# Splitting the PSUM evictions of attention head 0 between ScalarE and VectorE by item, and moving them between the two heads' work

## What was changed

Head 0's copy of an odd item stays on VectorE and that of an even item goes to ScalarE. On both engines it stands between the two heads' work on the next item: after the scan of head 0 and ahead of that of head 1 on VectorE, after the sigmoids of head 0 and ahead of those of head 1 on ScalarE. Head 1's copy stays where it was. Nothing is changed on TensorE or GpSimd, and no buffer or semaphore is added.

```diff
+    def on_dve(i, e):
+
+        return e == 0 and i % 2 == 1
+
...
 # ScalarE
                 for i in range(N + 2):
                     if i < N:
-                        for e in range(2):
-                            taking(i, e)
-                            keeping(i, e)
+                        taking(i, 0)
+                        keeping(i, 0)
+                    if 0 <= i - 1 < N and not on_dve(i - 1, 0):
+                        take(i - 1, 0)
+                    if i < N:
+                        taking(i, 1)
+                        keeping(i, 1)
                     if 0 <= i - 1 < N:
                         take(i - 1, 1)
                     for turn in range(TURNS - 1):
...
 # VectorE
                 for i in range(N + 1):
                     if i < N:
                         walk(i, 0)
+                    if 0 <= i - 1 < N and on_dve(i - 1, 0):
+                        take(i - 1, 0)
+                    if i < N:
                         walk(i, 1)
-                    if 0 <= i - 1 < N:
-                        take(i - 1, 0)
                     for turn in range(TURNS - 1):
                         if last_item[turn] + 5 == i:
                             sums(turn)
```

## The computation

```python
def sb_block(q, k, v, q_pos, k_pos):
    z = jnp.einsum('bqhd,bkhd->bhqk', q, k) * (SB_HEAD_DIM ** -0.5)
    earlier = k_pos[None, :] < q_pos[:, None]
    log_keep = jnp.where(earlier, jax.nn.log_sigmoid(-z), 0.0)
    log_w = jax.nn.log_sigmoid(z) + lax.cumsum(log_keep, axis=3, reverse=True) - log_keep
    a = jnp.where(earlier, jnp.exp(log_w), 0.0)
    return jnp.einsum('bhqk,bkhd->bqhd', a, v)
...
ob = stick_breaking(qb, k_all, v_all, past + jnp.arange(t), jnp.arange(past + t))
```

## Baseline

| | |
|---|---|
| time, median of 3 runs | 3637.36 us (3636.29 to 3638.62) |
| profiled execution: time, span | 3636.29 us, 3634.5 us |
| busy over the span: PE, DVE, ACT, POOL | 88%, 38%, 25%, 22% |
| granted TensorE clock, mean | 0.943 of full speed |
| copies into `AT` (VectorE, ScalarE) | 164 and 164 |
| first and last of these copies start at | 1650.5 us, 2175.7 us |

### Profiler output for the unedited kernel

The page is one execution under the profiler, slowest core; times in us unless marked ns, Lnnn a source line. Parts: engine busy times, 40 slices in busy tenths (PEclk is TensorE's granted clock), DMA queues, the critical chain, the costliest instruction groups (busy, mean ns, idle before and its releaser), DMA issues. The chain is left out here.

```text
span 3634.5 us, 59791 instructions
## 1 busy us (share of the span) xinstructions
PE 3195.7 (88%) x22007; PEld 2102.1 (58%) x22008; DVE 1364.3 (38%) x2646; ACT 900.5 (25%) x1913; POOL 798.1 (22%) x826
## 2 busy tenths in 40 slices
PE   7999999899688888887989988995899999899950
PEld 3454454577477777774555554553666666566630
DVE  2303112131155665656889883224111111011126
ACT  1111111111111111115778772221111111011111
POOL 0000000000133333325777660000000000000024
PEclk9999999999889999997999999997999999999985
DMA  8121222101113222221000022335667768936358
GB/s 319 64 83 60 71 81 81 50 34 48 39 48 113 75 99 89 75 97 40 25 13 16 10 96 96 115 115 197 237 255 264 270 229 336 377 131 239 134 169 300
DMA packets 240665, 471.51 MB, mean 130 GB/s; under 512 B 20298, under 2 KB 79378, under 8 KB 240546
## 3 DMA queue, kind: packets, MB, share of 16 engines
q1 hardware_dynamic: 185224, 345.67, 26.9%
q10 hardware_dynamic: 43548, 85.72, 6.5%
q0 software_dynamic: 11776, 38.58, 3.2%
HBM read 354.76 MB, written 115.15 MB: 129 GB/s over the span
## 5 line engine op out<-in xcount | busy, mean ns | idle before, releaser
L601 PE MATMUL p_pm<-hT,w_in 128*128 128x512 f32 (+1 forms) x1600 | 569.4, 517 | 9.7 <-issue 8.1
L601 PEld LDWEIGHTS p_pm<-hT,w_in 128*128 128x128 f32 x1600 | 304.7, 191 | 269.0 <-issue 242.0
L1756 POOL TENSOR_TENSOR a_A<-a_prod,a_A 128x512 f32<-128x512 f32 (+4 forms) x328 | 331.6, 1024 | 152.8 <-DVE a_prod L1700 148.0
L2414 DVE TENSOR_TENSOR e_h_<-e_sg,e_pu 128x128 f32<-128x128 f32 x162 | 46.7, 288 | 801.5 <-PE e_pu L2304 801.5
L2304 PE MATMUL e_pg<-e_wg,e_xT 128*64 128x256 f32 x2592 | 300.5, 385 | 18.5 <-DMA e_wu<-in_w_up 17.5
L2304 PE MATMUL e_pu<-e_wu,e_xT 128*64 128x128 f32 x5184 | 296.7, 273 | 0.0
L2316 PE MATMUL e_py<-e_wd,e_hT 128*64 128x512 f32 x1296 | 296.0, 598 | 0.0
L2304 PEld LDWEIGHTS e_pu<-e_wu,e_xT 128*64 128x64 f32 x5184 | 288.6, 137 | 11.7
L2289 POOL DMA_INDIRECT e_x_<-h_d,e_idx_ x82 | 77.9, 949 | 905.7 <-DVE e_idx_ L2405 859.3
L2304 PEld LDWEIGHTS e_pg<-e_wg,e_xT 128*64 128x64 f32 x2592 | 188.9, 139 | 151.6 <-issue 70.5
L1880 PE MATMUL x_po_<-w_out,x_mT 128*128 128x512 f32 (+1 forms) x544 | 243.2, 601 | 7.7 <-ACT x_mT L1923 7.7
(11 more groups left out here) (328 smaller groups left out, 4206.8 us busy)
## 6 DMA issues: line engine op xcount, KB each, us to landing
e_wg<-in_w_gate SPq DMA_DIRECT2D x32, 2048.0 KB, 9.6
e_wu<-in_w_up SPq DMA_DIRECT2D x32, 2048.0 KB, 15.2
e_wd<-in_w_down SPq DMA_DIRECT2D x32, 2048.0 KB, 17.6
y_d<-d_zero SPq DMA_DIRECT2D x16, 1536.0 KB
y_d<-e_y_ ACTq DMA_DIRECT2D x162, 128.0 KB, 4.9
w_later<-in_w_ada SPq DMA_DIRECT2D x16, 1024.0 KB, 5.5
w_in<-in_w_in SPq DMA_DIRECT2D x6, 2048.0 KB, 20.0
conv_d<-conv_out ACTq DMA_DIRECT2D x48, 256.0 KB, 2.0
```

Source lines behind the costliest of these rows:

```text
L601: mm = nc.tensor.matmul(out[:, 0:n], w[:, k, col:col + P], hT[:, k, a:a + n], start=(k == 0), stop=(k == KT - 1))
L1756: G_.tensor_tensor(A[i % 3][e][0:n, 0:W], prod[0:n, head, left + 1:right + 1], beta[i % 3][e][0:n, 0:W], ALU.mult).then_inc(s_a[e], 1)
```

## A guess before measuring

A loop of waits between engines in the attention was taken to set the pace. 3637 + 103 us (wide items) + 16 us (narrow items) gave about 3756 us, range 3705 to 3815.

## Measured

The edit cost 4.2% of the run time.

| | before | after |
|---|---|---|
| time, median | 3636.93 us (3636.29 to 3638.62, 4 runs) | 3791.61 us (3787.09 to 3793.56, 4 runs) |
| ratio, 95% interval | | 1.0423 (1.0405 to 1.0441) |
| span of the profiled execution | 3634.5 us | 3791.9 us |
| first and last copy into `AT` start at | 1650.5, 2175.7 us | 1653.3, 2330.0 us |

The account below looks back on a forecast made before the run.

Parts of the forecast that it names:

- the loop: Stick-breaking attention, about 530 us of the span: a loop with queues in it, not a full engine, sets the pace.
- The chain: Attention, wide items: scan gap, scores, transposes, copy, sigmoids (even items only) and scan add up; mean 4.35 us per item.
- 5.0 us for an item behind an even one: Attention: gap 0.14, scores 1.06, transposes 0.55, ScalarE's copy 0.59, two sigmoids 1.2, gap 0.15, scan 1.23, with 0.05 between.
- 3.7 us behind an odd one: Attention, VectorE's copy between the two scans: 0.14 + 1.06 + 0.55 + 0.05 + 0.66 + 1.23 us.
- the 3.4 us counted from the matmuls of one stretch of 50 us: Wide item before the change: 28 matmuls each, 412 in 50 us on TensorE, so about 3.4 us.
- the loss of one item: Attention: each wide item, four key blocks, was to lose 0.92 us, 103 us over 112 items.
- the narrow items: Attention, 52 items under four blocks wide: each loses perhaps a third of a wide item's loss, 16 us in all.
- The half clock: TensorE in the attention: its new gaps may bring stretches at half clock; no size given.
- The way to the other side: Attention: waits hidden and VectorE's load sets the pace; 0.33 us off per wide item, 37 us, to 3600 us; faster 0.04.
- no engine full: Attention, a wide 50 us stretch: VectorE busy 46.3 and ScalarE 41.5 us, so no engine was taken as full.

## Looking back

### Why the prediction was right on the loop and low on the size

**The main cause.** Each copy of head 0 was put between the two heads' work of the next item (an item is one step of the attention's loop, two heads and up to 512 keys), and it waits for transposes that TensorE issues behind the scores of a still later item. So the sigmoids and the scan of head 1, whose input was ready, are held up, and with them the next scores. The kernel went from 3636.93 to 3791.61 us. Two comparisons show the cause. With the same split between the engines but the copies left at their old places, the kernel took 3638.29 us, as before (ratio 0.9999, 0.9989 to 1.0009). With the copies in the new places and only the transposes of head 0 issued ahead of the scores, it took 3668.19 us instead of 3791.61 us, and the kernel before with that move took 3669.42 us: once the transposes of head 0 no longer stand behind the scores, the new places cost nothing more.

**ScalarE is the larger part.** With ScalarE's copy of even items in the middle and VectorE's of odd items back behind both scans, 118 us of the 155 us remained (3755.72 us). From the kernel with the split alone (3638.29 us) that one differs only in the place of ScalarE's copy, which therefore costs 117 us. Moving VectorE's copy between its scans as well added the other 36 us. With VectorE copying every item's head 0 between its scans and ScalarE untouched, the loss was 50 us (3687.12 us); with ScalarE copying every item in the middle, 230 us (3867.33 us, one run). The chain tells why: ScalarE's copy has two sigmoids and a scan behind it, VectorE's only the scan. Between these last two kernels an item of 512 keys differs by 5.04 - 3.82 = 1.22 us, and two sigmoids take 0.60 + 0.58 us.

**The chain held for wide items, by luck closer than its parts.** The prediction summed scores, half of the transposes, the copy, two sigmoids and a scan to 5.0 us for an item behind an even one, and scores, transposes, copy and scan to 3.7 us behind an odd one. From the end of one item's second scan to the end of the next item's, the trace after has 4.86 and 3.73 us in two neighbouring items. As means over the 112 items of 512 keys it has 5.05 and 4.00 us, together 4.53 and not 4.35. The 39 of them behind an odd one that no stretch at half clock touches took 3.73 us, the 17 touched ones 4.61. The kernel before was mis-sized the same way: it took 3.55 us for such an item, and not the 3.4 us counted from the matmuls of one stretch of 50 us. The two misses nearly cancel in the loss of one item, 0.97 us against 0.92. (The printed 4.35 and 3.4 us differ by 0.95, not 0.92.) Over the 112 items the sum rose from 398.1 to 506.8 us, 108.7 us, where 103 us was forecast.

**The term that was mis-sized: the narrow items.** The items of fewer than 512 keys were given a third of a wide item's loss, without a row to show it, 16 us in all. Their sum rose from 126.6 to 169.3 us, 42.7 us, or 0.84 us for each of 51 against 0.97 us for a wide one. By width the loss was 0.67 us for an item of one key block, 0.95 for two and 0.87 for three. So it hardly shrinks until the item is a quarter wide. The trace after shows two items of one block (timeline, 2109 to 2118 us), the first with narrow scores behind it and the second with wide ones:

```profile
2112.64 0.49 PE L1577 MATMUL a_z<-keysT,a_qin 64*128 64x128 f32 x4 [0.41 <-DVE a_prod L1708]
...
2113.07 0.44 PE L1586 MATMUL a_tr<-ident,a_A 128*128 128x128 f32 x2
...
2114.26 1.13 PE L1577 MATMUL a_z<-keysT,a_qin 64*128 64x512 f32 x4 [0.39 <-DVE a_prod L1708]
...
2115.32 0.44 PE L1586 MATMUL a_tr<-ident,a_A 128*128 128x128 f32 x2
...
2115.69 0.27 ACT L1649 COPY a_AT<-a_tr 128x128 f32<-128x128 f32 x1 [1.41 <-PE a_tr L1586]
...
2116.56 0.48 DVE L1708 TENSOR_TENSOR_SCAN a_prod<-a_z,a_prod,a_fresh 128x128 f32<-128x128 f32 x1 [1.67 <-ACT a_z L1635]
...
2117.19 1.13 PE L1577 MATMUL a_z<-keysT,a_qin 64*128 64x512 f32 x4 [1.06 <-DVE a_prod L1708]
```

At a quarter of the width the copy takes 0.27 us against 0.59 and the scan 0.48 against 1.23. The scores in an item's chain belong to the next item: from scores to transposes it is 1.06 us where that one is wide, and 2113.07 - 2112.64 = 0.43 us where it is narrow too. The second turn, behind an even item, takes 2.93 us, the first, behind an odd one, 1.62 us. The 26.7 us missing from this term and the 5.7 us of the wide items are 32 of the 36 us by which 3756 us fell short of 3791.61 us.

**The half clock was named and not priced.** The mean granted clock from 1950 to 2000 us is 0.93 after the change and 1.00 before. From the first item's scans to the last's, TensorE's clock was at 1.2 GHz instead of 2.4 for 114.8 us after and 46.5 us before. Both kernels have one long such stretch at the start of the attention. Beside it the clock fell 25 times after and 6 times before, for a few microseconds each, and after the change TensorE sat idle ahead of the scores all through the stage. Busy time over the attention, before and after (us of the stretch; PE, PEld, DVE, ACT, POOL; clock, DMA share, GB/s):

```profile
1640.00:2180.00 540.00, 482.65 (x4040) 303.85 (x4040) 448.43 (x664) 412.15 (x856) 377.12 (x362) 0.95 0.10 33
```

```profile
1640.00:2335.00 695.00, 512.79 (x4040) 326.51 (x4040) 425.60 (x584) 448.22 (x938) 380.60 (x363) 0.91 0.08 26
```

The same 4040 matmuls kept TensorE busy for 30.1 us more, and it sat idle for 182.2 us against 57.4 us. By a second count, which leaves out the items of the long stretch, the 43 items after the change that touch a stretch at half clock took together 38 us more than others of their width and parity; before, 13 items took 16 us more. So some 22 to 30 us of the loss may go through the clock. They are inside the sums above and follow from the gaps; no run isolates them. The Trainium skill (TensorE: Matmul & The Clock Gate, HAM oscillation) tells of a matmul kernel whose clock falls again at every tile, because TensorE waits there for a transfer. The trace agrees that more waiting went with more time at half clock, though the wait here is for a scan (120.8 us from 1650 to 2150 us against 34.6 us before).

**The way to the other side did not come.** If VectorE's load had set the pace, taking copies off it would have helped, up to 37 us. The split alone took 40 us of work off VectorE and the time stood still. The prediction called no engine full and named VectorE and ScalarE, 46.3 and 41.5 of 50 us; TensorE, busy for 46.71 of the same 50 us, was left out. Its scores, transposes and weighted sum of one wide item take 1.13 + 1.09 + 1.09 = 3.31 us, of the 3.55 us that the item took before the change. Whether TensorE's own work or the loop of waits set the pace before the change, no run here shows. After it the loop did: TensorE's idle time made up most of the loss.

The Trainium skill (Perfetto Trace Analysis, Tensor Engine Instruction) says that ScalarE, VectorE and GpSimd are strict FIFO. The trace agrees: ScalarE sat idle for 1.60 us ahead of the copy at 2060.03 us, while the sigmoids that stood behind it had their scores since the turn before. The same page (Identifying the Most-Contended Engine) says to optimize the engine with the highest occupancy first, and judges TensorE by other figures than its matmul time, the busy share of its weight loads among them. By that count VectorE came first in the attention before the change, with 439.94 of 520 us (85%) against 403.27 for ScalarE and 297.60 for the weight loads. The measurement decides here against going by that alone: moving 40 us of work off VectorE, onto ScalarE, changed nothing.

### What to carry to other kernels

Before a wait is put into an in-order stream, write down what stands behind it there, and what the awaited work stands behind on its own engine; then add up the ring from one buffer release to the next. Moving work between engines was free here, and moving a wait two instructions forward in ScalarE's stream cost 117 us. For small tiles count the same links again with the short rows: the scores in the ring are those of the next item, and keep the width of that one.

### What was not expected of the hardware

In the changed attention TensorE's clock fell to half 25 times for a few microseconds each, and its longest wait for a scan was 2.4 us (1650 to 2150 us). Around one such fall (columns as above):

```profile
2085.00:2090.00 5.00, 3.16 (x30) 2.03 (x29) 2.75 (x4) 3.46 (x7) 2.17 (x3) 1.00 0.00 1
2090.00:2095.00 5.00, 5.00 (x32) 3.49 (x30) 3.56 (x6) 2.54 (x5) 3.23 (x3) 0.66 0.00 0
2095.00:2100.00 5.00, 3.26 (x32) 2.04 (x28) 2.64 (x5) 3.73 (x7) 1.85 (x3) 1.00 0.02 3
```

TensorE had been busy for 3.16 of 5 us ahead of the fall, was busy for all 5.00 us of the stretch with the fall, and had the full clock again in the next. In the kernel before, the stretch from 1950 to 2000 us, with TensorE busy for 46.7 of 50 us, kept 1.00.
